# The order in which a multiply from PSUM walks through H

## The diff under test

The multiply of a block of gate tables into `H` is one instruction over the same 128 x 1,024 elements in both kernels. Before, the 8 tokens of the block were the inner axis and the 128 experts the outer one; now the experts are the inner axis and the tokens the outer one. So `H` is read and written with steps of 1,024 bytes instead of in runs of 8 words, and the tables in PSUM are read in their order instead of with steps of 512 bytes.

```diff
@@ -1074,8 +1074,8 @@
             else:
                 spare_hold(dve, S["g_done"], i * GB + (b + 1))
             toks = slice(n * BLK, (n + 1) * BLK) if i is None else bass.ds(i * (GB * BLK) + b * BLK, BLK)
-            hv = H[:, :, toks]
-            g = ps[:, 2 * (b % GB):2 * (b % GB) + 2, :].rearrange("p b (n i) -> p i (b n)", i=NK)
+            hv = H[:, :, toks].rearrange("p i n -> p n i")
+            g = ps[:, 2 * (b % GB):2 * (b % GB) + 2, :].rearrange("p b (n i) -> p (b n) i", i=NK)
             dve.tensor_tensor(hv, hv, g, ALU.mult).then_inc(S["g_used"], 1)
```

## The program it belongs to

```python
def peer_ffn(x, w_q, sub_keys, u_tab, v_tab):
    ...
    s = jnp.einsum('nhpd,pkd->nhpk', qry, sub_keys.astype(jnp.float32))
    s_top, i_top = lax.top_k(s, K)
    cand = (s_top[:, :, 0, :, None] + s_top[:, :, 1, None, :]).reshape(N, PEER_HEADS, K * K)
    cand_id = (i_top[:, :, 0, :, None] * PEER_NKEYS + i_top[:, :, 1, None, :]).reshape(N, PEER_HEADS, K * K)
    best, pos = lax.top_k(cand, K)
    expert = jnp.take_along_axis(cand_id, pos, axis=-1)
    gate = jax.nn.softmax(best, axis=-1)
    ...
        u = u_tab[ec]
        hid = jax.nn.gelu(jnp.einsum('cd,chkd->chk', xc, u).astype(jnp.float32), approximate=False)
        w = (gc * hid).astype(x.dtype)
        return jnp.einsum('chk,chkd->cd', w, v_tab[ec])
```

## The kernel as it stood

| | before |
|---|---|
| time, median of 3 runs | 1181.99 us (1181.79 to 1182.3) |
| profiled execution: its own time, its span | 1181.99 us, 1180.2 us |
| granted TensorE clock, mean over the span | 0.987 |
| busy share: PE, PEld, VectorE (DVE), ScalarE (ACT), GpSimd (POOL) | 93%, 82%, 69%, 53%, 46% |
| stage of the gate tables, 740 to 760 us: PE, DVE, ACT, POOL busy | 12.66, 20.00, 18.66, 11.72 of 20.00 us |

### One profiled run, no edit

One profiled execution on the slowest core, in us unless ns is written; L12 is line 12 of the kernel. 1 busy time (PEld: TensorE's weight loads), 2 busy tenths in 40 slices (PEclk: granted clock), 3 DMA queues, 4 the chain that ended last, 5 costly groups with the idle time before them and its releaser, 6 DMA issues.

```text
span 1180.2 us, 21974 instructions
## 1 busy us (share of the span) xinstructions
PE 1101.1 (93%) x6734; PEld 972.6 (82%) x6734; DVE 812.0 (69%) x1329; ACT 619.8 (53%) x882; POOL 547.8 (46%) x419
## 2 busy tenths in 40 slices
PE   6999999978999999999999976668999999999995
PEld 5888887668999999999999975557888888888884
DVE  4448654564467777777777799996666666666666
ACT  4357544542345555555545568996444444545452
POOL 5474345443443333433333336554555555555554
PEclk9999999997999999999999998999999999999998
DMA  6654443342455555555555540003555555555552
GB/s 223 219 195 143 143 161 125 125 143 89 161 172 184 178 180 185 185 178 180 187 184 178 180 141 1 0 0 121 182 193 182 193 181 192 185 188 185 188 189 95
DMA packets 52456, 186.34 MB, mean 158 GB/s; under 512 B 6208, under 2 KB 6592, under 8 KB 52432
## 3 DMA queue, kind: packets, MB, share of 16 engines
q1 hardware_dynamic: 51584, 182.87, 44.9%
q0 software_dynamic: 848, 3.15, 0.8%
HBM read 184.94 MB, written 1.05 MB: 158 GB/s over the span
## 4 chain that ended last, share of the span: by engine, by line
PE 80%; DVE 7%; issue 6%; ACT 3%; DMA 2%; POOL 1%; DVEq 1%; SPq 0%; ACTq 0%; POOLq 0%
PE ps L1173 16%; PE ps L1175 15%; PE ps L1174 15%; PE ps L1464 10%; PE ps L1465 10%; PE ps L1466 10%; DVE raw_ij L1066 2%; PE ps L1213 1%; DMA raw<-w_tiles_in 1%; ACT whi L471 1%; DVE wlo L728 1%; POOL wlo L323 1%; ACT hot_j L673 1%; PE ps L1400 1%; DVE xt L944 1%
## 5 line engine op out<-in xcount | busy, mean ns | idle before, releaser
L323 POOL TENSOR_TENSOR wlo<-raw,whi 128x256 fp32r<-128x256 f32 x341 | 446.6, 1310 | 567.5 <-ACT whi L471 566.7
L471 ACT ACTIVATE whi<-raw 128x1024 fp32r<-128x1024 f32 x344 | 364.3, 1059 | 472.0 <-DMA raw<-w_tiles_v 177.3
L728 DVE TENSOR_TENSOR wlo<-raw,whi 128x768 fp32r<-128x768 f32 x341 | 337.1, 989 | 274.8 <-ACT whi L471 256.9
L1173 PE MATMUL ps<-ahi,whi 128*128 128x256 f32 x1152 | 328.9, 285 | 2.6 <-DVE alo L975 1.4
L1175 PE MATMUL ps<-ahi,wlo 128*128 128x256 f32 x1152 | 327.3, 284 | 0.0
L1174 PE MATMUL ps<-alo,whi 128*128 128x256 f32 x1152 | 327.2, 284 | 0.0
L1173 PEld LDWEIGHTS ps<-ahi,whi 128*128 128x128 f32 x1152 | 222.5, 193 | 3.2 <-DVE alo L975 1.8
L1174 PEld LDWEIGHTS ps<-alo,whi 128*128 128x128 f32 x1152 | 222.5, 193 | 0.0
L1175 PEld LDWEIGHTS ps<-ahi,wlo 128*128 128x128 f32 x1152 | 222.3, 193 | 0.0
L1464 PE MATMUL ps<-whi,hhi 128*128 128x512 f32 x512 | 202.5, 395 | 1.1 <-POOL wlo L323 1.1
L1465 PE MATMUL ps<-wlo,hhi 128*128 128x512 f32 x512 | 202.2, 395 | 0.0
(11 more groups left out here) (193 smaller groups left out, 1014.9 us busy)
## 6 DMA issues: line engine op xcount, KB each, us to landing
raw<-w_tiles_u SPq DMA_DIRECT2D x128, 512.0 KB, 3.2
raw<-w_tiles_v SPq DMA_DIRECT2D x128, 512.0 KB, 3.2
raw<-w_tiles_in SPq DMA_DIRECT2D x64, 512.0 KB, 3.3
raw<-w_tiles_q SPq DMA_DIRECT2D x16, 512.0 KB, 3.3
raw<-w_tiles_out SPq DMA_DIRECT2D x8, 512.0 KB, 3.2
xraw<-xT SPq DMA_DIRECT2D x4, 256.0 KB, 6.1
xt<-x POOLq DMA_DIRECT2D x1, 1024.0 KB, 5.3
out<-xt SPq DMA_DIRECT2D x4, 256.0 KB, 2.1
```

What stands on the lines that cost most here:

```text
L323: pool.tensor_tensor(wlo[:, tile.slot, DVE_COLS:], raw[:, tile.slot, DVE_COLS:], whi[:, tile.slot, DVE_COLS:].bitcast(F32), ALU.subtract)\
L471: act.activation(whi[:, tile.slot, :], raw[:, tile.slot, :], ACT.Copy)\
L728: dve.tensor_tensor(wlo[:, tile.slot, 0:DVE_COLS], raw[:, tile.slot, 0:DVE_COLS], whi[:, tile.slot, 0:DVE_COLS].bitcast(F32), ALU.subtract)\
L1173: pe.matmul(out, ah, bh, start=start, stop=False)
```

## Timing with the edit

Change in run time: +0.88%.

| | before | after |
|---|---|---|
| time, median | 1181.99 us (1181.79 to 1182.3) | 1191.97 us (1191.3 to 1192.95) |
| span of the profiled execution | 1180.2 us | 1190.3 us |
| mean granted TensorE clock | 0.987 | 0.989 |

The changed kernel is slower by 10 us: ratio 1.0088, 95% interval 1.0074 to 1.0102.

What follows compares the result with a forecast made beforehand. VectorE was taken as the limit: 33.8 us for hops, less 2.2 us of tail waits and about 3 us from the hot build, gave +28 to +29 us, so 1,211 us, range 1,199 to 1,228.

Steps and rivals of the forecast that it cites:

- VectorE sets the pace: From 708 to 810 us the multiply and hot-vector building fill VectorE, 0.9 us idle in 58 instructions, about 3.26 us per block.
- fewer readers: Hot build, ranging from 1.85 to 2.22 us, meets fewer readers when VectorE alone limits; about 3 us given back.
- the price of the hops: Multiply into H, hopping 1,024 bytes at every element: likely 1,056 ns each, taken from ScalarE's widening copy, 32 x 1.06 = 33.8 us.
- The direction: Whole kernel: slower, chance 0.87, against same 0.10 and faster 0.03.
- the block's period of 3.26 us: Kernel before, 708 to 810 us: a block costs about 3.26 us from one multiply to the next.
- the tail's waits for TensorE: Tail of the kernel: two waits for PE given back, 2.2 us.
- The strongest other way: Multiply: VectorE's ports hide the hops, as with 512-byte hops in PSUM; time stays at 1,182 us; chance of same 0.10.
- The dearer way: Multiply: read and write penalties add, 2 x 1.06 us per block, about 1,245 us; no chance of its own given.
- the order in PSUM gives nothing back: Multiply's PSUM read, now in sequence: little to give back, since 1,207 ns was already about ScalarE's sequential copy pace.

## Afterwards

### Why the prediction missed

**The main cause of the 10 us.** In the kernel before, the multiply was not what a block waited for. VectorE's compare, which builds the raw one-hot vectors of a block and reads two operands from SBUF, stands still while GpSimd scales those of the block before, and this pair sets the period: 1.89 us of scaling, then 1.08 us of compare, then 0.28 us until the next scaling starts, 3.25 us. The multiply, which reads one operand from PSUM, ran beside the scaling, and when it was done the compare stood still for another 1.12 us (in one block its record begins at 745.90 us, the scaling ends at 747.02, the compare at 748.10). So the first 1.1 us of a longer multiply are free. The multiply grew by 1.35 us; what goes beyond the 1.12 us, and the compare's 1.21 us in place of 1.08, is 0.23 + 0.13 = 0.36 us per block, and the periods show 3.59 - 3.25 = 0.34 us. In the changed kernel the scaling ends before the multiply does, and VectorE's own work, 2.46 us from multiply to compare and 1.13 us from compare to multiply, is the period.

From the first to the thirtieth multiply the changed kernel took 104.0 us (708.18 to 812.16) and the kernel before 95.3 us (708.29 to 803.57): 8.7 us more, and not 29 x 0.34 = 9.9, because the kernel before spent 1.0 us more than 29 periods of 3.25 us, 0.6 us of it in its first four blocks. The last multiply started 8.8 us later (8.77) and, with nothing to cover it, took 1.36 us longer: together 10.1 us, the difference of the spans (1,190.3 and 1,180.2 us).

The runs that carry this: with half the multiply left out, the old order took 1,181.3 us instead of the 1,166 us or so that a VectorE paced by its own work would have given (an estimate, 30 blocks of 0.53 us less), and the compare's record took up the 0.5 us: it began earlier and still ended 1.08 us after the scaling. With a multiply of 2.02 instead of 1.21 us (only the write hopping) the time was 1,182.7 us, no change that can be measured. With GpSimd scaling 2 tokens of a block of 8 instead of 6 the compare took 1.22 us in the old order, and the time fell to 1,170.2 us. With 7 tokens, scaling and compare both grew by 0.26 us, and the old order took 1,189.3 us; with 7 tokens and the new order it was 1,194.7 us, so that the change cost 5.5 us there instead of 10. ScalarE's reads as the cause of the long compare are excluded by the runs with 2 and with 7 tokens.

**The step that failed: "VectorE sets the pace".** The prediction took the lack of idle time on VectorE, 0.9 us in 58 instructions, as proof that VectorE was the limit, and charged the added time nearly in full for all 32 blocks. The absence of idle time was true, but a blocked instruction counts as busy in the profile, and 1.1 us of each 2.2 us compare was such a block. The signs were in the same rows: one instruction of one size ranged from 1.85 to 2.22 us, and the prediction set this down to "fewer readers", worth 3 us in all; it was worth 0.94 us per block. The Trainium skill's "SBUF — State Buffer", sections "Who interferes with whom" and "Summary: rules for kernel authors", says that a VectorE instruction with two SBUF inputs contends with a GpSimd instruction that reads SBUF and that whichever comes second blocks fully, while one with at most one SBUF input, outside the modes that use two ports, doesn't contend; the traces agree, with the compare's end 1.07 to 1.10 us after the scaling's in 142 blocks of five kernels and a multiply that took 1.21 us with the scaling beside it.

**A term that was mis-sized: the price of the hops.** Charged was 1.06 us per multiply, the extra that ScalarE pays for reading with 16-byte steps. Measured was 1.35 us: 0.81 us for the hopping write and 0.54 us more with the hopping read on top. That hops of single words in SBUF cost time was right: with two adjacent words per hop, the multiply took 1.32 us. That ScalarE's price came as near as 0.3 us is luck, since no run shows that one engine's price follows from the other's. Over the kernel the multiply gained 32 x 1.35 = 43 us instead of 34, and the compare gave back 30 x 0.94 = 28 us instead of 3. The Trainium skill's "Vector Engine (DVE) Microarchitecture Reference", section 5.2, states 1.054 ns per column for sequential operands, nearly the same (1.065) for aligned runs of two words, 1.71 where the destination hops by 4 KiB at every element and 1.98 where all three operands do, 0.66 and 0.93 ns more, and 2.50 to 2.51 where the destination alone, or both sources, step by 24 words. Here the multiply took, over its 1,024 columns, 0.79 ns more per column with a hopping write (2,019 against 1,207 ns) and 1.32 more with write and read (2,558 ns), so these hops of 1,024 bytes were dearer than that section's of 4 KiB, though only two operands hopped here, and the write alone was cheaper than its steps of 24 words; for the pairs the trace comes near, with 0.11 ns more.

**What was right.** The direction; the block's period of 3.26 us; that the tail's waits for TensorE vanish: two waits of 1.10 and 1.12 us before, back-to-back multiplies after. The strongest other way, that the hops cost nothing and the time stays at 1,182 us, didn't occur. The dearer way, that the prices of read and write add, came true as far as the adding goes (0.81 and 0.54 us), not in its size of 2.1 us. The time did not land between 1,182 and 1,211 us by a smaller price, but because most of a larger one was hidden. That the order in PSUM gives nothing back fits the rows, but no run changed that order alone.

### What to carry to other kernels

A busy engine is not yet the limit: compare the records of one instruction of one size, and if their ends follow another engine's ends by a constant, part of the "busy" time may be a wait, and so slack for its neighbours. To price a slower instruction, first ask what the next instruction on its engine is really released by. And when an access pattern has to hop in SBUF, keep two adjacent words together: here this took the price from 1.35 to 0.11 us.

### What was not expected of the hardware

The exclusion between the compare and GpSimd's scaling is invisible in the idle columns: VectorE shows 0.1 us of idle time before 30 compares in the kernel before and in the one after, with records of 2.2 and 1.2 us. The multiply with one operand in PSUM was not slowed by GpSimd at all (1,207 to 1,221 ns with scalings of 1.9 and 0.7 us beside it), and single-word steps of 1,024 bytes in SBUF more than doubled it. Steps of 512 bytes in PSUM cost it nothing that shows: it took 1,207 ns, and a copy of as many elements that reads PSUM in sequence, earlier in the kernel before, took 1,217 ns:

```profile
L869 DVE COPY state<-ps 128x1024 f32<-128x1024 f32 x1 | 1.2, 1217 | 0.0
```
